# Seven block products in place of eight for the feed-forward up projections, with the products' operands kept at chosen addresses

## The chip, the cores and the metric

The kernel runs on one core of one Trainium2 chip. Its metric is the device time of one execution in microseconds (us), the median of the runs shown. A separate execution was profiled; all rows below come from it.

## What is computed

A block of five parts works on 512 tokens of width 1024: a gated feed-forward, dilated attention mixed with pooling, a second gated feed-forward, a retention layer and a stick-breaking attention layer. The change touches only the two feed-forwards, which differ in their weights alone:

```python
D_MODEL, SEQ, D_FF = 1024, 512, 2816
def swiglu(x, w1, w3, w2):
    return (jax.nn.silu(x @ w1) * (x @ w3)) @ w2

h = h + 0.5 * swiglu(rms_norm(h, ffn1_norm[l]), ffn1_w1[l], ffn1_w3[l], ffn1_w2[l])
...  # attention and pooling
h = h + 0.5 * swiglu(rms_norm(h, ffn2_norm[l]), ffn2_w1[l], ffn2_w3[l], ffn2_w2[l])
```

All inputs and outputs are float32.

## The kernel before, in words

Activations are held transposed: a chunk is 128 channels on the partitions by 512 tokens. Each engine has its own program, written out by hand in the order in which it runs, and the engines meet on counting semaphores; no scheduler moves anything.

A float32 matrix product is made of three TensorE passes. Weights and activations are split into a rounded part (`w_hi`, `x_hi`, type float32r) and a remainder (`w_lo`, `x_lo`); `passes` (PE, L1806 to L1808) issues hi by hi, hi by lo and lo by hi into one PSUM bank. In the rows a matmul is named out<-moving,stationary; every matmul loads its own 128x128 stationary block.

Weights come in slabs of 16 blocks of 128x128, 2048 columns and 1 MB. SP fetches them into a ring of two (`raw`), in `fetch`, which waits until the slab two earlier has been split. ScalarE (ACT) rounds a slab to `w_hi` and VectorE (DVE) subtracts to get `w_lo`; both do it in `prep`, one slab ahead of TensorE.

A feed-forward has 22 up slabs. Slab j holds chunk j of w1 and of w3, eight blocks each. `pair` runs them into two PSUM banks of `acc` (four banks in all): 2 x 8 x 3 = 48 matmuls with 512 moving columns. It waits for both banks before its first matmul. VectorE then multiplies the first bank by the token scale `rstd` (L1087), ScalarE takes the SiLU (L510), VectorE multiplies by the second bank (L1091), and the two engines split the product into `g_hi` (L512) and `g_lo` (L1022). A bank comes free with L1087, the other with L1091. After the 22 up slabs come 16 down slabs of 11 blocks, two for each of 8 output chunks, whose results are added to `h`.

`rstd` is not folded into the operand: TensorE starts on unnormalised `x`, and the first slabs are scaled afterwards. So at the start of each feed-forward VectorE's reciprocal (`rstd_of`, L1051) stands ahead of the first L1087, while TensorE is already one or two slabs on.

## Time and profile before

| what | value |
|---|---|
| median of 3 runs (lowest, highest) | 1918.72 us (1918.6, 1918.9) |
| the profiled execution's span | 1917.3 us |
| TensorE busy | 1906.2 us, 99% |
| VectorE busy | 1103.7 us, 58% |
| ScalarE busy | 740.7 us, 39% |
| up slabs of a feed-forward | 22, at 10.88 us |

The span runs from the first to the last instruction of the profiled execution; the median is 1.4 us above it. A busy TensorE is a queue without gaps, not TensorE at its peak: a matmul of 512 columns lasts 0.39 us in the rows, but the next starts 0.227 us after it. So matmuls are priced by the distance between starts.

### The profile page before, as it was taken

What the parts mean: (1) busy time and instruction counts of PE and PEld (TensorE: products, weight loads), DVE (VectorE), ACT (ScalarE), POOL (GpSimd) and SP (SyncE); (2) the same over time, 40 slices, a digit from 0 to 9 for tenths busy, and PEclk for the clock granted to TensorE, in tenths of its full rate; (3) what the DMA queues carried; (4) which work ended last, traced back from release to release, by engine and by line L of the source; (5) the groups of instructions that cost most, each with busy time, mean ns of one, the idle gap of its engine ahead of it and who ended that gap; (6) DMA issues with size and microseconds to landing.
All of it is one profiled execution on the core that took longest, in us unless ns stands there. A gap on an engine that the chain in (4) does not pass through costs nothing.

```text
span 1917.3 us, 23951 instructions
## 1 busy us (share of the span) xinstructions
PE 1906.2 (99%) x9261; PEld 1600.6 (83%) x9267; DVE 1103.7 (58%) x1323; ACT 740.7 (39%) x851; POOL 14.5 (1%) x23
## 2 busy tenths in 40 slices
PE   9999999999999999999999999999999999999998
PEld 7888888888888888888888888888888888888886
DVE  6344355678656575343455665455555886666666
ACT  5232233336362333222322343333334654444445
POOL 0000000000000000000000000000000000000000
PEclk9999999999999999999999999999999999999999
DMA  5322223421212322223223322222222122222123
GB/s 186 106 91 90 93 78 104 138 72 58 69 39 105 104 88 96 101 88 109 74 91 105 137 88 88 88 88 78 76 88 88 67 88 69 85 88 87 66 88 88
DMA packets 28360, 173.96 MB, mean 91 GB/s; under 512 B 3360, under 2 KB 4416, under 8 KB 11408
## 3 DMA queue, kind: packets, MB, share of 16 engines
q1 hardware_dynamic: 26432, 167.52, 25.1%
q0 software_dynamic: 1440, 5.10, 1.1%
q8 instruction: 39, 0.64, 0.1%
q10 hardware_dynamic: 432, 0.56, 0.1%
q14 instruction: 17, 0.14, 0.0%
HBM read 169.50 MB, written 3.67 MB: 90 GB/s over the span
## 4 chain that ended last, share of the span: by engine, by line
PE 98%; DVE 1%; DMA 0%; ACT 0%; issue 0%; DVEq 0%; POOL 0%
PE acc L1806 29%; PE acc L1808 29%; PE acc L1807 29%; PE att L1806 2%; PE att L1807 2%; PE att L1808 2%; PE acc L2007 1%; PE acc L2032 1%; DVE rstd L1051 0%; PE att L1922 0%; DMA decay<-in_decay 0%; PE acc L1812 0%; PE acc L1813 0%; PE acc L1814 0%; PE att L2327 0%; PE att L2326 0%
## 5 line engine op out<-in xcount | busy, mean ns | idle before, releaser
L1806 PE MATMUL acc<-x_hi,w_hi 128*128 128x512 f32 x1400 | 548.9, 392 | 0.1
L1808 PE MATMUL acc<-x_hi,w_lo 128*128 128x512 f32 x1400 | 545.2, 389 | 0.0
L1807 PE MATMUL acc<-x_lo,w_hi 128*128 128x512 f32 x1400 | 544.9, 389 | 0.0
L998 DVE TENSOR_TENSOR w_lo<-raw,w_hi 128x2048 fp32r<-128x2048 f32 x163 | 371.6, 2280 | 141.5 <-ACT w_hi L465 136.9
L465 ACT ACTIVATE w_hi<-raw 128x2048 fp32r<-128x2048 f32 x163 | 309.7, 1900 | 114.3 <-PE acc L1808 113.9
L1806 PEld LDWEIGHTS acc<-x_hi,w_hi 128*128 128x128 f32 x1400 | 262.8, 188 | 58.3 <-issue 1.9
L1807 PEld LDWEIGHTS acc<-x_lo,w_hi 128*128 128x128 f32 x1400 | 262.9, 188 | 55.5 <-issue 1.4
L1808 PEld LDWEIGHTS acc<-x_hi,w_lo 128*128 128x128 f32 x1400 | 262.7, 188 | 55.3
L510 ACT ACTIVATE tmp<-tmp 128x512 f32<-128x512 f32 x44 | 27.8, 632 | 288.6 <-DVE tmp L1087 288.6
L1806 PE MATMUL acc<-g_hi,w_hi 128*128 128x512 f32 x352 | 137.1, 390 | 0.0
L1808 PE MATMUL acc<-g_hi,w_lo 128*128 128x512 f32 x352 | 137.0, 389 | 0.0
L1807 PE MATMUL acc<-g_lo,w_hi 128*128 128x512 f32 x352 | 137.0, 389 | 0.0
L1087 DVE TENSOR_TENSOR tmp<-acc,rstd 128x512 f32<-128x512 f32 x44 | 30.4, 692 | 156.3 <-PE acc L1808 156.2
L1806 PEld LDWEIGHTS acc<-g_hi,w_hi 128*128 128x128 f32 x352 | 66.1, 188 | 14.6 <-DVE w_lo L998 1.2
L1808 PEld LDWEIGHTS acc<-g_hi,w_lo 128*128 128x128 f32 x352 | 66.1, 188 | 13.9
L1806 PE MATMUL acc<-w_hi,x_hi 128*128 128x512 f32 (+1 forms) x224 | 77.6, 346 | 0.0
L1807 PEld LDWEIGHTS acc<-g_lo,w_hi 128*128 128x128 f32 x352 | 66.1, 188 | 13.6
L1807 PE MATMUL acc<-w_lo,x_hi 128*128 128x512 f32 (+1 forms) x224 | 76.9, 344 | 0.0
L1808 PE MATMUL acc<-w_hi,x_lo 128*128 128x512 f32 (+1 forms) x224 | 76.9, 343 | 0.0
L1806 PE MATMUL acc<-w_hi,kv_hi 128*128 128x256 f32 x224 | 62.3, 278 | 0.0
L1807 PE MATMUL acc<-w_lo,kv_hi 128*128 128x256 f32 x224 | 62.0, 277 | 0.0
L1808 PE MATMUL acc<-w_hi,kv_lo 128*128 128x256 f32 x224 | 62.0, 277 | 0.0
(375 smaller groups left out, 2804.5 us busy)
## 6 DMA issues: line engine op xcount, KB each, us to landing
raw<-in_ffn_up SPq DMA_DIRECT2D x43, 1024.0 KB, 4.7
raw<-in_ret_head SPq DMA_DIRECT2D x24, 1024.0 KB, 4.8
...
```

Source lines behind the costliest of these rows:

```text
L465: nc.scalar.activation(w_hi[:, slot, 0:cols], raw[:, slot, 0:cols], ACT.Copy).then_inc(w_hi_ready, 1)
L510: nc.scalar.activation(t(j), t(j), ACT.Silu).then_inc(fn_ready, 1)
L998: tt(w_lo[:, slot, 0:cols], raw[:, slot, 0:cols], w_hi[:, slot, 0:cols].bitcast(F32), ALU.subtract).then_inc(w_ready, 1)
L1087: tt(t(j), acc[:, u.k % BANKS, :], rstd[:], ALU.mult).then_inc(acc_free, 1)
L1806: mm(dst, still[0], move[0], start=first, stop=False)
L1807: mm(dst, still[0], move[1], start=False, stop=False)
L1808: return mm(dst, still[1], move[0], start=False, stop=last)
L2007: last = nc.tensor.transpose(dst[i // TB][:, P * (i % TB):P * (i % TB) + P], tmp[:, at:at + P], ident[:])
L2032: last = mm(dst, va[:, k_blk, value_slot(g, head)].rearrange("p s d -> p (s d)"), turned_probs[:, k % 2, i].rearrange("p s q -> p (s q)"), ...
```

## The change

Three up slabs of each feed-forward stay as they were. The other 19 take Strassen's scheme (in Winograd's form) on 2x2 blocks: the rows are the chunk of w1 and that of w3, the inner dimension is cut into two halves of four blocks, and the tokens into EARLY and LATE halves of 256. Eight block products of 12 matmuls on 256 columns become seven, so a slab is 84 matmuls of 256 columns in place of 48 of 512.

Four sums of weight blocks are made for each slab. SP fetches the slab in three pieces (1024, 512 and 1024 columns), and a DMA of the POOL queue adds a further 1024 columns from DRAM onto the first piece in SBUF; VectorE makes the other two sums (`add_sums`, `add_sum4`). Four sums of activation blocks (`xt_hi`, `xt_lo`, and one that overwrites a quarter of `x`) are made once for each feed-forward, by VectorE and ScalarE, in `forms_first`, `forms_second` and `forms_third`. The products accumulate in three places of PSUM; ScalarE copies the state of two of them between products (`snap`), TensorE waits for these copies, and VectorE puts the outputs together.

The hidden chunks are taken in two halves of 11: three plain and eight seven-product slabs, the 8 down slabs of the first half, eleven seven-product slabs, the other 8 down slabs. `g_hi` and `g_lo` are half as long, and the room is used by the sums. Small paddings (`to_line_4` to `to_line_6`) set their addresses: modulo 512 bytes `w_hi`, `w_lo`, `x_hi` and `x_lo` lie at 256 as before, the sums of activations at 448, the blocks A12, A22 and S4 (`wc_hi`, `wc_lo`) at 64.

The sizes, and the loads: three on SP's queue and the adding one on POOL's.

```diff
+HALF = FC // 2
+FULL = 3
+SEVENS = (HALF - FULL, HALF)
+QUART = SLAB // PARTS
+SUMMED = slice(2 * QUART, SLAB)
...
+            def fetch_seven(w, again):
+                slot, third = n.k % RING, v.k % RING
+                if again:
+                    sp.wait_ge(pair_free, v.k - 1)
+                else:
+                    sp.wait_ge(w_ready, n.at(1))
+                sp.dma_start(raw[:, slot, SUMMED], w[:, SUMMED]).then_inc(pair_landed[third], 16)
+                sp.wait_ge(w_ready, n.at(1))
+                sp.dma_start(raw[:, slot, QUART:2 * QUART], w[:, 3 * QUART:]).then_inc(raw_landed[slot], 16)
+                if v.k >= RING:
+                    sp.wait_ge(wc_ready, 2 * (v.k - RING) + 1)
+                sp.dma_start(raw_c[:, third, :], w[:, 0:2 * QUART]).then_inc(c_landed[third], 16)
+                n.next()
+                v.next()
...
+            def add_pairs(name, first_slab, v):
+                for half in range(2):
+                    slab = first_slab + (FULL if half == 0 else HALF + DC)
+                    for i in range(SEVENS[half]):
+                        third, slot = v.k % RING, (slab + i) % RING
+                        pool.wait_ge(pair_landed[third], v.landed())
+                        pool.dma_start(raw[:, slot, SUMMED], dram[name][half * SEVENS[0] + i][:, QUART:3 * QUART],
+                                       accum_op=ALU.add).then_inc(added_pair[third], 16)
+                        v.next()
```

ScalarE:

```diff
+            def split_pair():
+                third, slot = v.k % RING, n.k % RING
+                act.wait_ge(added_pair[third], v.landed())
+                act.wait_ge(seg_done, s.at())
+                nc.scalar.activation(w_hi[:, slot, SUMMED], raw[:, slot, SUMMED], ACT.Copy).then_inc(pair_hi_ready, 1)
...
+            def split_sum4():
+                act.wait_ge(sum4_ready, v.k)
+                act.wait_ge(seg_done, s.at())
+                nc.scalar.activation(wc_hi[:, 2 * QUART:], sum4[:], ACT.Copy).then_inc(wc_hi_ready, 1)
...
+            def forms_first(gain):
+                for c in range(TB):
+                    ins = nc.scalar.activation(form_q[:, c, :], h[:, TB + c, LATE], ACT.Copy, scale=gain[:, TB + c:TB + c + 1])
+                ins.then_inc(hi_ready, 1)
+                act.wait_ge(val_ready, val.next())
+                for c in range(TB):
+                    ins = nc.scalar.activation(xt_hi[:, 0, c, :], form_d[:, c, :], ACT.Copy, scale=gain[:, c:c + 1])
+                ins.then_inc(hi_ready, 1)
...
+            def forms_second():
+                act.wait_ge(val_ready, val.next())
+                nc.scalar.activation(xt_hi[:, 1, :, :], form_d[:], ACT.Copy, scale=-1.0).then_inc(hi_ready, 1)
+                split_val(xt_hi[:, 2, :, :], form_q[:])
...
+            def forms_third():
+                act.wait_ge(seg_done, s.at())
+                split_val(x_hi[:, 0:TB, LATE], form_b[:])
...
+            def seven(chunk, first, last):
+                two, one = acc[:, u.k % BANKS, :], acc[:, (u.k + 1) % BANKS, :]
+                split_sum4()
+                if not first:
+                    gate_up()
+                snap(1, t(0)[:, EARLY], two[:, EARLY])
+                if not first:
+                    split_val(g_hi[:, chunk - 1, :], t(4))
+                snap(2, t(0)[:, LATE], one[:, EARLY])
+                if last:
+                    prep()
+                else:
+                    split_pair()
+                snap(3, t(1)[:, EARLY], two[:, EARLY])
+                if not last:
+                    split_one()
+                snap(5, t(1)[:, LATE], two[:, EARLY])
+                if not last:
+                    split_c(6)
+                s.next(PRODUCTS)
+                u.next(2)
```

VectorE (`low_one` and `low_sum4` are like `low_pair` and `low_c`, for the other pieces):

```diff
+            def add_sums():
+                slot, third = n.k % RING, v.k % RING
+                now = raw[:, slot, :]
+                dve.wait_ge(added_pair[third], v.landed())
+                dve.wait_ge(raw_landed[slot], n.landed())
+                tt(now[:, 0:QUART], now[:, 2 * QUART:3 * QUART], now[:, QUART:2 * QUART], ALU.add).then_inc(sum2_ready, 1)
...
+            def add_sum4():
+                slot, third = n.k % RING, v.k % RING
+                dve.wait_ge(c_landed[third], v.landed())
+                dve.wait_ge(sum2_ready, v.k + 1)
+                if v.k:
+                    dve.wait_ge(wc_ready, 2 * v.k)
+                tt(sum4[:], raw[:, slot, 0:QUART], raw_c[:, third, 0:QUART], ALU.add).then_inc(sum4_ready, 1)
...
+            def low_pair():
+                slot = n.k % RING
+                dve.wait_ge(pair_hi_ready, v.k + 1)
+                tt(w_lo[:, slot, SUMMED], raw[:, slot, SUMMED], w_hi[:, slot, SUMMED].bitcast(F32), ALU.subtract).then_inc(pair_free, 1)
...
+            def low_c():
+                third, cols = (v.k - 1) % RING, slice(0, 2 * QUART)
+                dve.wait_ge(wc_hi_ready, 2 * v.k - 1)
+                tt(wc_lo[:, cols], raw_c[:, third, :], wc_hi[:, cols].bitcast(F32), ALU.subtract).then_inc(wc_ready, 1)
...
+            def seven_open():
+                add_sums()
+                add_sum4()
+                low_pair()
+                low_one()
...
+            def forms_first(gain):
+                tt(form_d[:], h[:, 0:TB, EARLY], h[:, 0:TB, LATE], ALU.subtract).then_inc(val_ready, 1)
+                dve.wait_ge(hi_ready, hi.at(2))
+                hi.next(2)
+                for c in range(TB):
+                    stt(xt_lo[:, 0, c, :], form_d[:, c, :], gain[:, c:c + 1], xt_hi[:, 0, c, :].bitcast(F32), ALU.mult, ALU.subtract)
+                for c in range(TB):
+                    ins = stt(form_d[:, c, :], form_d[:, c, :], gain[:, c:c + 1], form_q[:, c, :], ALU.mult, ALU.add)
+                ins.then_inc(val_ready, 1)
...
+            def last_quarter():
+                two = acc[:, u.k % BANKS, :]
+                dve.wait_ge(seg_done, s.next())
+                tt(t(2)[:, LATE], two[:, EARLY], rstd[:, LATE], ALU.mult).then_inc(acc_free, 2)
+                u.next(2)
...
+            def gate_up():
+                dve.wait_ge(fn_ready, fn.next())
+                tt(t(4), t(2), t(3), ALU.mult).then_inc(val_ready, 1)
...
+            def seven(chunk, first, last):
+                if not first:
+                    last_quarter()
+                if not last:
+                    add_sums()
+                if not first:
+                    gate_up()
+                low_c()
+                low_sum4()
+                if not first:
+                    low(g_lo[:, chunk - 1, :], t(4), g_hi[:, chunk - 1, :])
+                if not last:
+                    add_sum4()
+                if last:
+                    prep()
+                else:
+                    low_pair()
+                    low_one()
+                one = acc[:, (u.k + 1) % BANKS, :]
+                dve.wait_ge(seg_done, s.at(4))
+                dve.wait_ge(snap_ready, SNAPS * snaps.k + 1)
+                tt(t(2)[:, EARLY], t(0)[:, EARLY], att[:, snaps.k % BANKS, EARLY], ALU.add).then_inc(dve_step, 1)
+                dve.wait_ge(snap_ready, SNAPS * snaps.next())
+                tt(t(3)[:, LATE], t(0)[:, LATE], t(1)[:, LATE], ALU.subtract)
+                dve.wait_ge(dve_step, step.next())
+                tt(t(2)[:, EARLY], t(2)[:, EARLY], rstd[:, EARLY], ALU.mult)
+                dve.wait_ge(seg_done, s.at(6))
+                tt(t(3)[:, EARLY], one[:, EARLY], t(1)[:, EARLY], ALU.subtract)
+                s.next(6)
...
+            def ffn(gain, next_gain, weights=None, by_class=False, begun=False):
+                for j in range(FULL):
+                    if j == FULL - 1:
+                        seven_open()
+                    elif not begun:
+                        prep()
+                    if j == 0:
+                        rstd_of()
+                        forms_first(gain)
+                    if j == 1:
+                        forms_second(gain)
```

TensorE:

```diff
+            def product(dst, still, move, first, done=seg_done):
+                for c in range(TB):
+                    ins = joint(dst, (still[0][:, c * BLK:(c + 1) * BLK], still[1][:, c * BLK:(c + 1) * BLK]),
+                                (move[0][:, c, :], move[1][:, c, :]), first and c == 0, c == TB - 1)
+                ins.then_inc(done, 1)
...
+            def seven(first):
+                pe.wait_ge(w_ready, n.at(RING + 1))
+                slot = n.k % RING
+                n.next()
+                s2, a11, s1, s3 = ((w_hi[:, slot, QUART * k:QUART * (k + 1)], w_lo[:, slot, QUART * k:QUART * (k + 1)]) for k in range(4))
+                a12, a22, s4 = ((wc_hi[:, QUART * k:QUART * (k + 1)], wc_lo[:, QUART * k:QUART * (k + 1)]) for k in range(3))
+                b11, b21, b22, t4 = ((x_hi[:, rows, cols], x_lo[:, rows, cols]) for rows, cols in
+                                     ((slice(0, TB), EARLY), (slice(TB, DC), EARLY), (slice(TB, DC), LATE), (slice(0, TB), LATE)))
+                t1, t2, t3 = ((xt_hi[:, k, :, :], xt_lo[:, k, :, :]) for k in range(3))
+                two, one = bank(), bank()
+                snap, third = SNAPS * v.k, 2 * v.k
+                v.next()
+                product(two[:, EARLY], a11, b11, True)
+                if first:
+                    pe.wait_ge(forms_ready, first)
+                product(one[:, EARLY], s3, t3, True)
+                pe.wait_ge(snap_ready, snap + 1)
+                product(two[:, EARLY], s2, t2, False)
+                pe.wait_ge(wc_ready, third + 1)
+                product(att[:, (v.k - 1) % BANKS, EARLY], a12, b21, True)
+                pe.wait_ge(snap_ready, snap + 3)
+                product(two[:, EARLY], s1, t1, False)
+                if first:
+                    pe.wait_ge(forms_ready, first + 1)
+                product(one[:, EARLY], a22, t4, False)
+                pe.wait_ge(wc_ready, third + 2)
+                pe.wait_ge(snap_ready, snap + 4)
+                product(two[:, EARLY], s4, b22, False)
...
+                pair()
+                for half in range(2):
+                    for i in range(SEVENS[half]):
+                        seven(forms if half == i == 0 else None)
+                    op.next(HALF)
+                    for c in range(DC):
                         dst = bank()
...
+                        w = slab()
+                        for k in range(HALF):
+                            if c == 0 and k in (0, HALF - 1):
+                                pe.wait_ge(op_ready, op.at(-1 if k == 0 else 0))
+                            last = passes(dst, w(k), (g_hi[:, k, :], g_lo[:, k, :]), k == 0, k == HALF - 1)
+                        last.then_inc(seg_done, 1)
```

At the start of the first feed-forward VectorE stands as follows before the change, from the reciprocal to the second slab's work (L1087, L1091 and L1022 are the three steps on a slab's result):

```order
L1051 RECIPROCAL rstd<-tmp 128x512 [waits fn_ready]
L1087 TENSOR_TENSOR tmp<-acc,rstd 128x512 [waits seg_done,att_free]
L1091 TENSOR_TENSOR tmp<-tmp,acc 128x512 [waits fn_ready,seg_done]
L1022 TENSOR_TENSOR g_lo<-tmp,g_hi 128x512 [waits hi_ready]
L1087 TENSOR_TENSOR tmp<-acc,rstd 128x512 [waits seg_done]
```

and so after it, at the same place (L1359, L1363 and L1180 are the same three steps):

```order
L1209 RECIPROCAL rstd<-tmp 128x512 [waits fn_ready]
L1283 TENSOR_TENSOR form_d<-h 128x1024 [waits att_free]
L1287 SCALAR_TENSOR_TENSOR xt_lo<-form_d,gains,xt_hi 128x256 [waits hi_ready]
L1287 SCALAR_TENSOR_TENSOR xt_lo<-form_d,gains,xt_hi 128x256 x3
L1289 SCALAR_TENSOR_TENSOR form_d<-form_d,gains,form_q 128x256 x4
L1359 TENSOR_TENSOR tmp<-acc,rstd 128x512 [waits seg_done]
L1363 TENSOR_TENSOR tmp<-tmp,acc 128x512 [waits fn_ready,seg_done]
L1180 TENSOR_TENSOR g_lo<-tmp,g_hi 128x512 [waits hi_ready]
L1294 SCALAR_TENSOR_TENSOR form_q<-h,gains,form_q 128x256 x4
L1297 SCALAR_TENSOR_TENSOR xt_lo<-form_d,xt_hi 128x1024 [waits hi_ready]
L1299 SCALAR_TENSOR_TENSOR form_b<-h,gains,form_d 128x256 x4
L1180 TENSOR_TENSOR xt_lo<-form_q,xt_hi 128x1024 [waits hi_ready]
```

Nine instructions now stand between the reciprocal and the first step on slab 0, and ten between slab 0's last step and slab 1's first.

On the same engine an up slab inside the loop is these steps before the change (rows that only set registers stand between them):

```order
L998 TENSOR_TENSOR w_lo<-raw,w_hi 128x2048 [waits w_hi_ready]
L1086 ISA
L1087 TENSOR_TENSOR tmp<-acc,rstd 128x512 [waits seg_done]
L1089 REGISTER_ALU
L1091 TENSOR_TENSOR tmp<-tmp,acc 128x512 [waits fn_ready,seg_done]
```

and a seven-product slab these, from the end of the slab before it to the assembly of its own result, which one further row (L1344, 128x256) ends:

```order
L1310 TENSOR_TENSOR tmp<-acc,rstd 128x256 [waits seg_done]
L1245 TENSOR_TENSOR raw<-raw 128x512 [waits raw_landed1,added_pair0]
L1315 TENSOR_TENSOR tmp<-tmp 128x512 [waits fn_ready]
L1270 TENSOR_TENSOR wc_lo<-raw_c,wc_hi 128x1024 [waits wc_hi_ready]
L1274 TENSOR_TENSOR wc_lo<-sum,wc_hi 128x512 [waits wc_hi_ready]
L1180 TENSOR_TENSOR g_lo<-tmp,g_hi 128x512 [waits hi_ready]
L1253 TENSOR_TENSOR sum<-raw,raw_c 128x512 [waits wc_ready,sum2_ready,c_landed0]
L1258 TENSOR_TENSOR w_lo<-raw,w_hi 128x1024 [waits pair_hi_ready]
L1263 TENSOR_TENSOR w_lo<-raw,w_hi 128x1024 [waits w_hi_ready]
L1338 TENSOR_TENSOR tmp<-tmp,att 128x256 [waits snap_ready,seg_done]
L1340 TENSOR_TENSOR tmp<-tmp 128x256 [waits snap_ready]
L1342 TENSOR_TENSOR tmp<-tmp,rstd 128x256 [waits dve_step]
```

VectorE's four steps have become thirteen, and the split of A12 and A22 (L1270), for which TensorE's fourth product waits, stands behind the gate product (L1315) of the slab before.

## Rows read from the trace of the kernel before

**Rows 1.** The page: span, busy time by engine, chain that ended last.
```profile
span 1917.3 us, 23951 instructions
...
PE 1906.2 (99%) x9261; PEld 1600.6 (83%) x9267; DVE 1103.7 (58%) x1323; ACT 740.7 (39%) x851; POOL 14.5 (1%) x23
...
PE 98%; DVE 1%; DMA 0%; ACT 0%; issue 0%; DVEq 0%; POOL 0%
```
**Rows 2.** Window of up slabs: us; PE, PEld, DVE, ACT, POOL; clock, DMA, GB/s.
```profile
31.00:250.00 219.00, 219.00 (x968) 181.31 (x968) 89.04 (x83) 62.53 (x62) 0.00 (x0) 1.00 0.26 91
```
**Rows 3.** An up slab, timeline: start, length, engine, line [idle before <-releaser].
```profile
138.88 0.39 PE L1808 MATMUL acc<-x_hi,w_lo 128*128 128x512 f32 x1
...
139.31 0.69 DVE L1087 TENSOR_TENSOR tmp<-acc,rstd 128x512 f32<-128x512 f32 x1 [3.83 <-PE acc L1808]
140.77 0.69 DVE L1091 TENSOR_TENSOR tmp<-tmp,acc 128x512 f32<-128x512 f32 x1 [0.77 <-ACT tmp L510]
...
150.19 0.69 DVE L1087 TENSOR_TENSOR tmp<-acc,rstd 128x512 f32<-128x512 f32 x1 [3.83 <-PE acc L1808]
...
140.04 0.63 ACT L510 ACTIVATE tmp<-tmp 128x512 f32<-128x512 f32 x1 [6.88 <-DVE tmp L1087]
141.60 0.63 ACT L512 ACTIVATE g_hi<-tmp 128x512 f32 x1 [0.93 <-DVE tmp L1091]
```
**Rows 4.** Three unbroken runs of 256-column matmuls: every third (count, ns, first and last start).
```profile
L1806 PE MATMUL acc<-w_hi,kv_hi x32: 276/276/334, 1595.3 to 1605.9; 128*128 128x256 f32 x32
...
L1806 PE MATMUL acc<-w_hi,kv_hi x32: 281/281/283, 1539.5 to 1550.5; 128*128 128x256 f32 x32
...
L1806 PE MATMUL acc<-w_hi,x_hi x32: 277/283/283, 428.2 to 439.3; 128*128 128x256 f32 x32
```
**Rows 5.** Lengths by shape: groups (busy us, mean ns), lines (min/median/max ns), two neighbours.
```profile
L1022 DVE TENSOR_TENSOR sp_lo<-tmp,sp_hi 128x1280 fp32r<-128x1280 f32 x16 | 23.8, 1490 | 20.5 <-ACT sp_hi L923 19.0 <-ACT sp_hi L481 1.3
...
L1233 DVE TENSOR_TENSOR stage<-acc,stage x16: 414/415/416, 462.7 to 560.4; 128x256 fp32r<-128x256 f32 x16
...
L1074 DVE SCALAR_TENSOR_TENSOR sv_lo<-acc,r_tok,sv_hi x32: 473/475/484, 1520.8 to 1865.7; 128x256 fp32r<-128x256 f32 x32
...
L973 ACT ACTIVATE tmp<-y_sb x3: 1061/1062/1062, 1900.0 to 1905.6; 128x1024 f32<-128x1024 f32 x3
...
L633 ACT ACTIVATE stage<-acc x16: 377/378/400, 461.3 to 559.6; 128x256 fp32r<-128x256 f32 x16
...
1012.65 0.69 DVE L1038 TENSOR_TENSOR ssq<-ssq,tmp 128x512 f32<-128x512 f32 x1
1013.25 0.75 DVE L1061 SCALAR_TENSOR_TENSOR x_lo<-h,gain_ret,x_hi  x1
```
**Rows 6.** The first feed-forward's start, timeline.
```profile
25.27 3.34 DVE L1051 RECIPROCAL rstd<-tmp 128x512 f32<-128x512 f32 x1
...
28.65 0.69 DVE L1087 TENSOR_TENSOR tmp<-acc,rstd 128x512 f32<-128x512 f32 x1
...
30.11 0.69 DVE L1091 TENSOR_TENSOR tmp<-tmp,acc 128x512 f32<-128x512 f32 x1 [0.77 <-ACT tmp L510]
...
30.89 0.46 PE L1806 MATMUL acc<-x_hi,w_hi 128*128 128x512 f32 x1
```
**Rows 7.** The second feed-forward's start, timeline.
```profile
732.72 3.35 DVE L1051 RECIPROCAL rstd<-tmp 128x512 f32<-128x512 f32 x1 [2.42 <-ACT tmp L492]
...
740.76 2.29 DVE L998 TENSOR_TENSOR w_lo<-raw,w_hi 128x2048 fp32r<-128x2048 f32 x1 [1.11 <-ACT w_hi L465]
...
738.83 1.90 ACT L465 ACTIVATE w_hi<-raw 128x2048 fp32r<-128x2048 f32 x1
...
746.79 0.39 PE L1806 MATMUL acc<-x_hi,w_hi 128*128 128x512 f32 x1
```
**Rows 8.** DMA issues of 512 KB on the POOL queue: KB, us to landing; the first accumulates.
```profile
result<-y_sb POOLq DMA_DIRECT2D x3, 512.0 KB, 5.6
...
rope_a<-in_rope_a POOLq DMA_DIRECT2D x1, 512.0 KB, 4.0
```

261 lines of the change are left out of this document (170 added, 91 removed).

## Prediction

> **What bounds the kernel now.** I read the page first: TensorE is busy for 1906.2 of 1917.3 us, and the chain that ended last is 98% TensorE [rows 1]. So the time is the sum of matmul distances, and another engine matters only where TensorE would wait for it. Then I read the stretch the change replaces: in 219 us of up slabs VectorE works 89 us and ScalarE 62.5, so there is room for more work beside TensorE, and the granted clock is 1.00 [rows 2]. Then one slab in the timeline: VectorE's first step on a slab comes at 139.31 and on the next at 150.19, so a slab of 48 matmuls takes 10.88 us, 0.227 each [rows 3]. The same rows give the lags between engines. VectorE starts 0.43 us after the start of the last matmul it waits for, that is 0.2 after that matmul's successor starts. ScalarE starts 0.04 to 0.14 after VectorE ends, VectorE 0.10 after ScalarE ends (140.67 to 140.77).
>
> **Term 1, the matmuls.** In 38 slabs (19 in each feed-forward) 48 matmuls of 512 columns become 84 of 256. Three unbroken runs of 256-column matmuls, each with a new stationary block, show the price; 32 of every third matmul span 93 distances [rows 4]. They give (1605.9 - 1595.3)/93 = 0.114 us, 0.118 (1539.5 to 1550.5) and 0.119 (428.2 to 439.3). The first two runs have the stationary operand `kv`, the third `x`, all moving `w`. In the third both operands lie at 256 modulo 512 bytes; `kv` was put at 64, and the change's new operands stand to their partners as `kv` to `w` (64 against 256, 256 against 448). Only the first product (A11 by B11, 12 matmuls) has both at 256. So I take 12 x 0.120 + 72 x 0.114 = 1.44 + 8.21 = 9.65 us for a slab, 1.23 less than 10.88, and 38 x 1.23 = **46.8 us less**. The bounds: all 84 at 0.119 give 10.0 and 33 us less; one interval less, 0.113 for the 72, gives 9.58 and 49 less. The down slabs keep their 16 x 33 matmuls.
>
> **Does VectorE keep up?** The trace has neither this sequence nor 1024 columns. From 0.69 at 512 [rows 3] and 1.49 at 1280 [rows 5], 1024 take 0.69 + 0.80 x 512/768 = 1.22, and 256 take 0.415 [rows 5]. Thirteen instructions: five of 512 (the two sums, the gate product, the splits of S4 and of g) = 3.45; three splits of 1024 = 3.66; five of 256 = 2.08; together 9.19. Back to back each starts 0.09 before its predecessor ends (1012.65 + 0.69 against 1013.25, [rows 5]), so 8.1 to 9.2 us out of 9.65. ScalarE: 3 x 1.06 + 3 x 0.63 + 4 x 0.38 = 6.6.
>
> Waits count too, so I lay the slab out, from TensorE's first matmul at 0 (products start at 0, 1.44, 2.81, 4.18, 5.54, 6.91, 8.28). The last quarter of the slab before ends at 0.2 + 0.42 = 0.62; ScalarE rounds S4 until 0.83 and does the SiLU until 1.4; the gate product runs 1.5 to 2.2, the split of A12 and A22 until 3.3. The fourth product waits for that, at 4.18: 0.9 to spare. The snapshots, each due one product after the one that they copy, end at 2.0, 3.4, 4.75 and 7.5, for products that start at 2.81, 5.54 and 8.28: about 0.8 to spare. The next slab's `w_lo` is done at 7.4, and VectorE's last row, after product six, at 8.9; the next work comes at 9.85. I price all this at nothing. The cover is those 0.8 us; if it is gone, VectorE sets the slab.
>
> **The adding DMA.** Per slab it stands on a loop over two slabs: `low_pair` frees the place, SP loads 512 KB, POOL adds 512 KB, VectorE sums and splits again. The nearest rows are 512 KB in 4.0 us and an adding DMA of 512 KB (to DRAM) in 5.6 [rows 8]. Loop: 4.0 + 0.1 + 5.6 + 0.1 + 5.7 (from `add_sums` to the end of `low_pair` above) = 15.5, or 7.8 a slab, under 9.65. So nothing. SP's other two pieces wait on splits of an earlier slab and hold up no load that is due.
>
> **Term 2, the start of the first feed-forward.** This is where TensorE waits. Before, VectorE follows its reciprocal (25.27 + 3.34) at once with slab 0, ends L1091 at 30.80, and the third slab, which needs both banks of slab 0, starts at 30.89, just in time [rows 6]. Now nine instructions stand between. `form_d` runs 28.65 to 29.87; ScalarE's four quarters (0.38) end at 31.4; eight VectorE instructions of 256 with a scalar (0.475 [rows 5], 0.39 back to back) end at 34.65. Slab 0 then: 35.3; SiLU 36.0; L1363 ends at 36.8. The third slab starts at 36.85: **6.0 us late**. Slab 0's split ends at 38.4. Then the second group: 4 x 0.39, one of 1024 (1.2), 4 x 0.39 and a split (1.14) until 43.8; slab 1's three steps, with ScalarE between, until 47.6; `seven_open` (0.61 + 0.61 + 1.14 + 1.14 = 3.5) until 51.05. TensorE has finished the third slab at 47.7: **3.4 late**. Then ScalarE has the third slab's two steps, the rounding of `form_b` and S4 ahead of the first snapshot, which ends at 55.8 in place of 53.9: **1.9**; and VectorE has the third slab's steps, a split and a sum ahead of the split of A12, done at 58.0 against 57.2: **0.8**. Sum 12.1 us. By 62.5 VectorE has caught up.
>
> **Term 3, the start of the second.** The reciprocal ends at 736.07; the same nine push L1363 to 744.3, which the third slab, at 746.79, does not feel [rows 7]. But the third slab's own weights are now split behind it: ScalarE's rounding (1.90) moves from 738.83 to 745, VectorE's 2.29 from 740.76 to 746.9 to 749.2: 2.5 late. From there as above: forms until 754.6, slab 1 until 758.3, `seven_open` until 761.8 against 760.1: 1.7 late; then 1.9 and 0.8. Sum 6.9 us.
>
> The turn between the halves costs nothing: `seven_open` (3.5 us and 1.6 of the down slab's own steps) has a down slab of 33 x 0.227 = 7.5 us beside it.
>
> **The clock.** The clock reads 1.00 where TensorE never stops [rows 2]; no row shows 6 us of idleness in the middle. If it fell to the lower level for the whole third slab, that slab would take 10.9 us more, of which 3.4 are hidden by the wait that follows: at most 7.5 us, and I take 0 to 2. The Trainium skill (TensorE: Matmul & The Clock Gate, HAM oscillation) says that idle gaps of a few microseconds send the clock back to 1.2 GHz; by it part of these 7.5 us is paid. No row here bears on it.
>
> **Sum.** -46.8 + 12.1 + 6.9 = -27.8 on the profiled 1917.3: 1889.5. The median stands 1.4 above the span, so **1891 us**, 1.4% faster.
>
> **Rivals.** (a) The 256-column matmuls run at 0.119 throughout: only 33 us are won, and 33 - 19 = 14 remain: 1905. For it speaks that the same operands `w` and `kv` ran at 0.114 and at 0.118 in different places [rows 4], so the addresses alone do not fix the price. (b) VectorE becomes the bound: at 10% over the lengths above, waits included, a slab takes about 10.1 and 38 x 0.78 - 19 = 11 remain: 1908. (c) The opposite sign: the adding DMA, which VectorE and ScalarE both wait for early in a slab, is late. With L for its time the loop is 9.9 + L, a slab half of it; it binds from L = 9.4, and from 10.9 (a slab of 10.38, which the 19 us of the starts eat up) the kernel is slower than before. At L = 13 a slab takes 11.45: 38 x 0.57 + 19 = 41 us slower, 1959. The row for it is 5.6 us, on an almost empty queue and with DRAM as the target. The Trainium skill (SBUF — State Buffer, SBUF: two separate sides) describes how a DMA issued from GpSimd starves while VectorE holds the port that the two share, which would make L long beside a VectorE that works 85% of the time; it says this of two-port modes, and that two-input `tensor_tensor` work, which is what VectorE does here, was not seen to do it. No row here has such a DMA beside a busy VectorE. (d) The forms cost TensorE little, because ScalarE and VectorE overlap better than I lay them out: half of the 19 us, 1881.
>
> **Chances.** The forecast (1884 to 1898) 0.52; (a) 0.15; (b) 0.08; (c) 0.08; (d) 0.13; smaller mishaps, spread about no change, 0.04. A measurement of this kernel tells 0.2% (3.8 us) from no change: faster 0.86, same 0.04, slower 0.10. The range runs from 1878, just under (d) with the lower matmul price (1879), to 1909, just past (b).
>
> **What would show it.** After: a slab of 84 matmuls in 9.6 to 9.7 us; the third slab of the first feed-forward starting near 36.9 and the first product of 256 columns near 51; gaps of about 2.5 and 1.7 us in the second; no TensorE wait for VectorE or ScalarE in the later seven-product slabs; the adding DMA landing within 7 us. Wrong if the distance of 256-column matmuls is over 0.116, if `raw` sums or `w_hi` wait for the POOL queue's DMA, or if the starts cost under 10 or over 28 us.

## The result and the profile after

| | before | after |
|---|---|---|
| median, us (lowest to highest of 4 runs) | 1918.66 (1918.54 to 1918.9) | 1907.26 (1902.86 to 1909.84) |
| ratio, 95% interval | | 0.9939 (0.9926 to 0.9951) |
| profiled execution: time, span | 1918.7, 1917.3 | 1909.84, 1908.0 |

The change is 11.4 us faster (0.6%), where 27.8 were forecast. The kernel's runs now lie 7 us apart, those of before 0.4. The profiled execution is the longest of the four, so its losses are at the upper end. Times below are of it; the last column of the table further down adds up to its 9.3 us. One execution of e8 (below), at a granted clock of 0.555, took 3120 us and is left out wherever e8 is counted.

The page: TensorE is still busy 98% of the span. The chain that ended last is 57% TensorE [rows 1: 98%], but it could only be followed back to 757.83 us, through the last 60% of the span, so most of the difference is the part that is missing. In the last 60% it now leads through DMAs too.
```profile
span 1908.0 us, 26759 instructions
...
PE 1873.2 (98%) x10629; PEld 1636.7 (86%) x10635; DVE 1300.1 (68%) x1737; ACT 874.1 (46%) x1139; POOL 47.3 (2%) x61
...
PE 57%; DVE 1%; DMA 1%; issue 0%; ACT 0%; DVEq 0%; POOL 0%; ACTq 0%
```
A regular slab of seven products in the timeline: first matmul of the slab, of products two, four and six, and of the next slab.
```profile
73.50 0.28 PE L2092 MATMUL acc<-x_hi,w_hi 128*128 128x256 f32 x1
...
74.94 0.29 PE L2092 MATMUL acc<-xt_hi,w_hi 128*128 128x256 f32 x1
...
77.69 0.28 PE L2092 MATMUL att<-x_hi,wc_hi 128*128 128x256 f32 x1
...
80.48 0.28 PE L2092 MATMUL acc<-x_hi,wc_hi 128*128 128x256 f32 x1
...
83.31 0.28 PE L2092 MATMUL acc<-x_hi,w_hi 128*128 128x256 f32 x1
```
A slab takes 83.31 - 73.50 = 9.81 (before 10.88, [rows 3]). Of the 38 slabs 34 take 9.79 to 9.85 us: no wait of 0.1 us or more in them. The first product (1.44) costs what was forecast, products two and three 2.75 for 24 matmuls (0.1146); six and seven take 2.83 for 24, 0.118, not 0.114. The fourth, like them with A12, A22 or S4 as one operand, runs at 0.118 too, the fifth at 0.115.

What TensorE waits for, over the whole span (us in total, times, longest):
```profile
PE acc L2086 <- DVE tmp L1363: 6.1, 1, 6.1
PE att L2092 <- DVE wc_lo L1270: 5.6, 4, 3.6
PE acc L2092 <- ACT tmp L627: 2.8, 2, 1.4
PE att L2147 <- DVE rstd L1209: 2.4, 2, 1.3
PE acc L2086 <- DVE w_lo L1156: 2.3, 1, 2.3
```
The first and fifth lines are the late third slabs, the third the first snapshots: the starts, as forecast. The second is new: 3.6 us of it stand at 196 us, in the first slab of the second half, where the prediction has nothing. The fourth is new too.

The two starts in the timeline: last matmul before the third slab, its first, and the first of 256 columns.
```profile
30.96 0.39 PE L2088 MATMUL acc<-x_hi,w_lo 128*128 128x512 f32 x1
37.45 0.77 PE L2086 MATMUL acc<-x_hi,w_hi 128*128 128x512 f32 x1 [6.10 <-DVE tmp L1363]
...
51.31 0.39 PE L2092 MATMUL acc<-x_hi,w_hi 128*128 128x256 f32 x1 [0.34 <-DVE w_lo L1263]
...
745.68 0.39 PE L2088 MATMUL acc<-x_hi,w_lo 128*128 128x512 f32 x1
748.39 0.50 PE L2086 MATMUL acc<-x_hi,w_hi 128*128 128x512 f32 x1 [2.32 <-DVE w_lo L1156]
...
761.00 0.32 PE L2092 MATMUL acc<-x_hi,w_hi 128*128 128x256 f32 x1
```
The third slab starts at 37.45 (36.85 was forecast), the first seven-product slab at 51.31 (51). [rows 6, 7] had 30.89 and 746.79.

Windows, with the granted clock third from the right: behind the late third slab, behind the gap at 196 us, behind the second feed-forward's late third slab, a run of regular slabs, and the turn.
```profile
37.45:42.55 5.10, 5.10 (x12) 4.04 (x13) 4.55 (x10) 2.52 (x3) 0.00 (x0) 0.50 0.00 0
...
200.19:206.39 6.20, 6.20 (x29) 6.20 (x30) 4.10 (x6) 0.72 (x2) 0.00 (x0) 0.50 0.59 194
...
749.10:752.51 3.41, 3.41 (x10) 2.63 (x9) 3.41 (x8) 1.06 (x1) 0.00 (x0) 0.50 0.73 198
...
209.00:307.00 98.00, 98.00 (x841) 97.96 (x840) 82.34 (x128) 61.50 (x98) 6.04 (x7) 1.00 0.61 161
172.00:198.00 26.00, 24.55 (x126) 20.85 (x125) 12.39 (x12) 6.29 (x7) 2.58 (x3) 1.00 0.76 184
```
Behind these gaps, 6.5, 3.9 and 2.7 us between the starts of two matmuls, TensorE runs at 0.50 (1.2 GHz) for 5.1, 6.2 and 3.4 us, then at 1.00 again. The Trainium skill (TensorE: Matmul & The Clock Gate, HAM oscillation) says that idle gaps of a few microseconds do this; the trace agrees for these three. Not every such gap does it in the other runs (last section). The queues are busier at the turn (0.76) than among regular slabs (0.61).

The turn in the timeline, four engines: SyncE loads the right half of the second slab, GpSimd issues the DMA that adds to it, VectorE sums it and only then splits A12 and A22 for the current slab, TensorE waits for that.
```profile
192.22 0.28 PE L2092 MATMUL acc<-x_hi,w_hi 128*128 128x256 f32 x1
...
196.28 0.28 PE L2094 MATMUL acc<-xt_hi,w_lo 128*128 128x256 f32 x1
200.19 0.58 PE L2092 MATMUL att<-x_hi,wc_hi 128*128 128x256 f32 x1 [3.63 <-DVE wc_lo L1270]
...
208.65 0.28 PE L2092 MATMUL acc<-x_hi,w_hi 128*128 128x256 f32 x1
...
181.86 0.33 SPq L396 DMA_DIRECT2D raw<-in_ffn_seven  x1
...
189.60 0.85 POOL L494 DMA_DIRECT2D raw<-in_ffn_seven  x1 [8.94 <-DMA raw<-in_ffn_seven]
...
198.31 0.69 DVE L1245 TENSOR_TENSOR raw<-raw 128x512 f32<-128x512 f32 x1 [4.47 <-DMA raw<-in_ffn_seven]
198.91 1.22 DVE L1270 TENSOR_TENSOR wc_lo<-raw_c,wc_hi 128x1024 fp32r<-128x1024 f32 x1
```
From the load's issue to that of the adding DMA 189.60 - 181.86 = 7.74 us pass, and the adding DMA lands 8.6 us later (the view of that one issue):
```profile
DMA to landing us min/median/max: 8.6/8.6/8.6
```
Together that is 16.4 us, where 4.0 + 5.6 were taken from [rows 8]. The slab takes 16.43 us, 6.63 over a regular one: 3.79 of waiting and 2.84 at the lower clock.

VectorE behind the first feed-forward, the split before the change and then the split and the reciprocal after it: the split stands behind a wait for the next stage's constants, which has grown from 1.24 to 3.53 us, and pushes the reciprocal back.
```profile
374.37 2.29 DVE L998 TENSOR_TENSOR w_lo<-raw,w_hi 128x2048 fp32r<-128x2048 f32 x1 [1.24 <-DMA ident_b<-in_ident_b]
...
374.23 2.29 DVE L1156 TENSOR_TENSOR w_lo<-raw,w_hi 128x2048 fp32r<-128x2048 f32 x1 [3.53 <-DMA ident_b<-in_ident_b]
376.44 3.35 DVE L1209 RECIPROCAL rstd<-tmp 128x512 f32<-128x512 f32 x1
```
DMA issues of the last 17 us (the last number is the median to landing): 7.1 us; before, the same two took 5.5.
```profile
result<-y_sb POOLq DMA_DIRECT2D x2, 512.0 KB, 7.1
```

| term, us | forecast | measured, and how |
|---|---|---|
| matmuls of 38 slabs | -46.8 | -41.0 (38 x (10.88 - 9.80)) |
| first start | +12.1 | +11.8: 6.26 late, 2.98 in the third slab, 2.60 in the first of seven |
| second start | +6.9 | +6.7: 2.48, 1.73, 2.53 |
| turns | 0 | +7.7: 6.63 and 1.07 |
| reciprocals behind the two feed-forwards | not seen | +2.2: gaps of 1.73 and 1.47, before 0.45 and 0.51 |
| last store's issue to the end | not seen | +3.3: 7.38, before 4.09 |
| sum | -27.8 | -9.3, and the spans differ by 9.3 |

### The profile page after: what moved, and what is told of

It reads as the page before. It is cut to its first block, busy times and chain, and to the rows that moved or that the text cites. A ratio compares the mean times of both kernels' runs of the same rounds, so it can differ in the third digit from the quotient of the medians.

```text
span 1908.0 us, 26759 instructions
## 1 busy us (share of the span) xinstructions
PE 1873.2 (98%) x10629; PEld 1636.7 (86%) x10635; DVE 1300.1 (68%) x1737; ACT 874.1 (46%) x1139; POOL 47.3 (2%) x61
## 4 chain that ended last, share of the span: by engine, by line
PE 57%; DVE 1%; DMA 1%; issue 0%; ACT 0%; DVEq 0%; POOL 0%; ACTq 0%
PE acc L2086 14%; PE acc L2088 14%; PE acc L2087 14%; PE acc L2092 3%; PE acc L2094 3%; PE acc L2093 3%; PE att L2087 2%; PE att L2088 2%; PE att L2086 2%; DMA raw<-in_ffn_seven 1%; PE att L2092 0%; PE att L2094 0%; PE att L2093 0%; DMA decay<-in_decay 0%; PE att L2641 0%; PE att L2640 0%
## 5 line engine op out<-in xcount | busy, mean ns | idle before, releaser
L1156 DVE TENSOR_TENSOR w_lo<-raw,w_hi 128x2048 fp32r<-128x2048 f32 (+1 forms) x125 | 284.6, 2277 | 78.6 <-ACT w_hi L532 70.4
L2086 PE MATMUL acc<-x_hi,w_hi 128*128 128x512 f32 x792 | 313.9, 396 | 9.8 <-DVE tmp L1363 6.1
L2088 PE MATMUL acc<-x_hi,w_lo 128*128 128x512 f32 x792 | 310.1, 392 | 0.0
L2087 PE MATMUL acc<-x_lo,w_hi 128*128 128x512 f32 x792 | 310.0, 391 | 0.0
L532 ACT ACTIVATE w_hi<-raw 128x2048 fp32r<-128x2048 f32 (+1 forms) x125 | 237.4, 1899 | 128.4 <-PE acc L2088 128.0
L2086 PEld LDWEIGHTS acc<-x_hi,w_hi 128*128 128x128 f32 x792 | 149.7, 189 | 45.6 <-issue 9.1
L2087 PEld LDWEIGHTS acc<-x_lo,w_hi 128*128 128x128 f32 x792 | 149.7, 189 | 32.0 <-issue 1.2
L2092 PE MATMUL acc<-xt_hi,w_hi 128*128 128x256 f32 x456 | 127.7, 280 | 2.8 <-ACT tmp L627 2.8
L2093 PE MATMUL acc<-xt_lo,w_hi 128*128 128x256 f32 x456 | 127.0, 278 | 0.0
L2094 PE MATMUL acc<-xt_hi,w_lo 128*128 128x256 f32 x456 | 126.9, 278 | 0.0
L627 ACT ACTIVATE tmp<-acc 128x256 f32<-128x256 f32 x152 | 58.2, 384 | 81.7 <-PE acc L2094 80.9
```

Source lines behind the costliest of these rows:

```text
L532: nc.scalar.activation(w_hi[:, slot, 0:cols], raw[:, slot, 0:cols], ACT.Copy).then_inc(w_hi_ready, 1)
L627: nc.scalar.activation(dst, src, ACT.Copy).then_inc(snap_ready, 1)
L1156: tt(w_lo[:, slot, 0:cols], raw[:, slot, 0:cols], w_hi[:, slot, 0:cols].bitcast(F32), ALU.subtract).then_inc(w_ready, 1)
L2086: mm(dst, still[0], move[0], start=first, stop=False)
L2087: mm(dst, still[0], move[1], start=False, stop=False)
L2088: return mm(dst, still[1], move[0], start=False, stop=last)
```

## The experiments

Each was timed beside the kernel before, on its chip (1917.9 to 1918.9). "Ratio" is to that kernel, with its 95% interval; after stands at 0.9939.

**e1. The adding DMA left out.**
```diff
-                        pool.wait_ge(pair_landed[third], v.landed())
-                        pool.dma_start(raw[:, slot, SUMMED], dram[name][half * SEVENS[0] + i][:, QUART:3 * QUART],
-                                       accum_op=ALU.add).then_inc(added_pair[third], 16)
-                act.wait_ge(added_pair[third], v.landed())
+                act.wait_ge(pair_landed[third], v.landed())
```


> Leaves out the adding DMA: the right half of each slab keeps what SyncE loaded, so S1 and S3 are not sums. Theory A: the stall at the turn between the halves (3.9 us before the fourth product of the first seven-product slab, 1.08 us in the second feed-forward, and the half clock behind the first, together 7.7 us) comes from the late landing of the adding DMA. Then both gaps are gone, the clock does not fall at 199 us, the time is about 1900, and the runs agree within 1 us, for the 7 us spread of the changed kernel would be that DMA's. Theory B: VectorE's and ScalarE's own work at the turn is the bound, the DMA only the last to be named: a gap of 1 us or more stays, the time is 1905 to 1909. Both expect 9.80 us for a slab of 84 matmuls elsewhere; if the adding DMA also slowed the matmuls, it falls towards 9.65 and the time to 1894.

Measured: 1901.55 (1900.5 to 1902.3), ratio 0.9914 (0.9897 to 0.9931). At 196 us there is no gap, the clock stays at 1.00 from 44 us to the end of TensorE's work, and every slab but the first of each feed-forward takes 9.79 to 9.85. The runs lie 1.8 us apart. Theory A holds for the gap; whether the DMA also makes the spread is not shown (see e9). A slab takes 9.80 without the DMA too, so it does not slow the matmuls. In the waits by line, that for `wc_lo`, 5.6 us in the changed kernel, is down to the two starts:
```profile
PE att L2089 <- DVE wc_lo L1267: 1.2, 2, 0.6
```

**e2. Order at the turn.**
```diff
-                if not last:
+                if not (last or first):
                     add_sums()
...
                 low_c()
                 low_sum4()
+                if first:
+                    add_sums()
```
(and on ScalarE the third snapshot ahead of `split_pair`)

> Only the order changes, in the first seven-product slab of each half: VectorE splits A12, A22 and S4 before it sums the next slab, and ScalarE takes the third snapshot before it rounds the next slab's sums. Theory A1: the late DMA costs so much only because work for the current slab is queued behind its wait. Then the gap of 3.9 us at 196 us goes, the next slab's own splits end about 0.8 us late, the clock stays, and the time is about 1901. Theory A2: the DMA is late for the next slab by as much; the 3.9 us move one slab on, and the clock falls there: 1906 to 1908. At the second feed-forward's turn the gap of 1.08 us is before the second slab, which this order does not touch: it stays in both.

Measured: 1902.94 (1901.5 to 1904.2), ratio 0.9920 (0.9903 to 0.9936); no gap at either turn; the gap of 1.08 us that was expected to stay at the second is gone too. The profile does not prove A1: in this execution the adding DMA had landed before 194.97, where VectorE starts its sum without waiting, so that the old order would have cost little. No run is above 1904.2, where the changed kernel reaches 1909.8; that fits A1 but does not show it (see e9).

**e5. Other loads held back until the piece to be added to has landed.**
```diff
                 sp.wait_ge(w_ready, n.at(1))
+                sp.wait_ge(pair_landed[third], v.landed())
                 sp.dma_start(raw[:, slot, QUART:2 * QUART], w[:, 3 * QUART:]).then_inc(raw_landed[slot], 16)
```


> SyncE holds the two other pieces of a slab (256 and 512 KB) until the piece that the adding DMA waits for has landed. Theory C: that piece takes 5.4 and 7.7 us at the turn in place of 4.0, and the adding DMA 8.6 in place of 5.6, because other pieces are on the way at the same time; alone in front, the second slab's sums land near 193 us in place of 198, no gap is left at the turn and the time is that of e1, 1901 to 1902. Rival D: the adding DMA is slow whatever runs beside it, or the held pieces become the late ones: gaps stay or move to L1253 and L587 (which wait for the 512 KB piece), 1907 or more.

Measured: 1913.96 (1911.3 to 1917.5, 10 runs), ratio 0.9978 (0.9968 to 0.9988): slower than after. The first load at the turn lands in 3.8 us, as theory C has it, but the adding DMA behind it takes 8.6 beside the pieces that were held, the second 9.8; the gap is 3.7 us and the second feed-forward's turn grows to 2.6. Theory C's time (1901 to 1902) fell and rival D's (1907 or more) came: holding back only moves the same bytes.

**e9. A12 and A22 of the second half's first two slabs loaded while the down slabs run.**
```diff
+                    if half == 0:
+                        for i in range(RING):
+                            fetch_c(dram[name + "_seven"][SEVENS[0] + i], v.k + i)
                     with loop(sp, DC // 2 - 1, (n, 2)) as i:
```


> SyncE loads A12 and A22 of the second half's first two slabs (2 x 512 KB) ahead of the third down slab, while the DMA queues are nearly idle (busy 0.28 from 134 to 172 us, 0.83 from 174 to 198). Theory C2: at the turn the queues as a whole are the bound, for the second slab's sums want 3 x 1.8 MB through them in 24 us; with 1 MB less in that stretch the second adding DMA lands 4 us sooner, near 194, the gap at 196 us goes or falls under 1 us, the clock stays, and the time is 1901 to 1903. Rival D: the adding DMA takes 8 to 9 us beside any other load, however much: it still lands near 198, the gap stays at 3 us or more, 1906 to 1908.

Measured: 1902.77 (1901.7 to 1903.9), ratio 0.9918 (0.9903 to 0.9933); no gap at either turn. Here the DMA's part can be read: the adding DMA is issued 187.75 - 182.52 = 5.2 us after the load and takes 5.4, and VectorE's sum starts at 194.53, not 198.31, in place before the split is due. The second slab's load, adding DMA and sum in the timeline:
```profile
182.52 0.33 SPq L401 DMA_DIRECT2D raw<-in_ffn_seven  x1
...
187.75 0.85 POOL L503 DMA_DIRECT2D raw<-in_ffn_seven  x1 [7.51 <-DMA raw<-in_ffn_seven]
...
194.53 0.69 DVE L1254 TENSOR_TENSOR raw<-raw 128x512 f32<-128x512 f32 x1
```
The window of the turn, where the queues' busy share (last but one) falls from 0.76 to 0.55:
```profile
172.00:198.00 26.00, 26.00 (x138) 22.39 (x137) 15.79 (x18) 8.71 (x11) 2.58 (x3) 1.00 0.55 135
```
Time and gap are as theory C2 has them, but one profile does not prove it. The turn was left as it was in e3, e4, e6, e7, e8 and e10 (below), and of these e3, e4, e6 and e7 have no such gap either: their first slab of the second half loses at most 0.2 us. What goes with the gap is the time of the second slab's adding DMA: 8.6 us in the changed kernel, 8.5 in e8 and 8.1 in e10, with waits of 3.8, 3.4 and 2.2 us, and 5.4 to 6.3 in the four without (e9 5.4). The same view as above, for e8 and e3:
```profile
DMA to landing us min/median/max: 8.5/8.5/8.5
...
DMA to landing us min/median/max: 5.4/5.4/5.4
```
In the three slow cases SyncE issues the third slab's first load (189.03 in the changed kernel) before the adding DMA (189.60) or at most 0.5 us after it, in the four others 0.8 us or more after. That the two get in each other's way is an inference from this. The spread of the runs decides nothing either: e3 and e4, with the old turn, lie within 2.3 us, as e9 does.

**e3, e4, e7, e10. The starts.** All put more plain slabs at the head; they differ in where the forms stand.
```diff
-FULL = 3
+FULL = 5
...
                     if j == 0:
                         std_of()
-                        forms_first(gain)
-                    if j == 1:
-                        forms_second()
...
                     nc.scalar.activation(g_hi[:, j, :], t(2 + j % 2), ACT.Copy).then_inc(hi_ready, 1)
                     s.next(2)
                     u.next(2)
+                    if j in (1, 2):
+                        prep()
+                    if j == 1:
+                        forms_first(gain)
+                    if j == 2:
+                        forms_second()
```
This is e10 on ScalarE; VectorE's order is changed alike. `prep()` is the split of the slab due next. e3, e4 and e7 have `FULL = 4`; in e3 the forms stay where they were, in e4 they stand behind the plain slab's steps (j = 0 and 1) without the earlier `prep()`, in e7 `prep()` and `forms_first` are at j = 1, `forms_second` behind `seven_open`, and the first snapshot ahead of the last plain slab's SiLU.

> Four plain slabs in place of three at the head of each feed-forward, the forms where they were. Two more plain slabs cost 2 x 1.08 = 2.2 us. Theory S: the first slab of seven products waits for VectorE's backlog, and 10.9 us more of matmuls let VectorE work it off: the 2.60 and 2.53 us that this slab loses in the two feed-forwards go, the late third slab (6.26 and 2.48 us, and 3.0 and 1.7 behind it at the lower clock) stays: 1907 - 5.1 + 2.2 = 1904. Rival: the backlog is not worked off, the waits in the first slab of seven stay: 1909.5.

> As e3, and both engines make the first two groups of forms behind the plain slab's own steps instead of ahead of them. Theory S: all of the two starts' 18.6 us (11.84 and 6.74) is VectorE's order, and nothing waits for the forms until the first slab of seven products: the third slab starts at 30.9, the clock never falls there, 18.6 less and 2.2 more: 1891. Rival: the forms' 14 us of VectorE work do not fit beside the plain slabs and half of the starts stays: 1900; if the order gives nothing the time is e3's.

> Four plain slabs, and the forms stand where nothing is due behind them: the first group behind the second plain slab's steps and the split of the fourth plain slab, the second group behind the split of the first seven-product slab; ScalarE takes the first snapshot before the fourth plain slab's own steps. Theory S2: the 7.8 us that e4 lost before its fourth plain slab are the split of that slab, queued behind both groups of forms; with this order VectorE has 2.3 + 2.1 + 6.8 + 2.1 + 3.5 + 5.5 us of work between 31 and 54 us, beside 22 us of matmuls, and the starts lose under 3 us in all: 1907.3 - 18.6 + 2.2 + 2 = 1893. Rival: VectorE's steps take longer than laid out, and at least 8 us of waits stay: 1898 to 1901.

> Five plain slabs; the forms stand behind the second and third slabs' steps, each time behind the split of the slab that is due next. e7 showed VectorE's chain end at 58.1 us, because a plain slab's three steps take 3.6 us with ScalarE between (2.1 without), and TensorE had 53.2 us of matmuls. With 10.9 us more it has 64: theory S3 expects no wait before the third product of the first seven-product slab, no half clock at the starts, and only the 1.6 us before that product left: 1907.3 - 18.6 + 4 x 1.08 + 3 = 1896. If waits of the starts come back whatever stands beside them: 1903 or more, as e3, e4 and e7.

Measured: e3 1905.65, ratio 0.9935 (0.9919 to 0.9952); e4 1904.56, 0.9927 (0.9910 to 0.9943); e7 1904.26 (1900.3 to 1907.6), 0.9927 (0.9910 to 0.9945); e10 1900.33 (1895.4 to 1904.6), 0.9904 (0.9887 to 0.9921). With four plain slabs my theories S and S2 fell: what the starts lose moved, it did not go. That e3's time lies near S's 1904 is luck: its first slabs of seven still take 12.05 and 12.42 us, as before, and its profile has no gap at the first turn. In e4 the third slab starts on time, but the fourth loses 7.6 us, since its split stands behind both groups of forms (e4's timeline, TensorE and VectorE):
```profile
50.08 0.80 PE L2088 MATMUL acc<-x_hi,w_hi 128*128 128x512 f32 x1 [7.43 <-DVE w_lo L1157]
...
47.74 2.29 DVE L1157 TENSOR_TENSOR w_lo<-raw,w_hi 128x2048 fp32r<-128x2048 f32 x1
```
In e7 the plain slabs run unbroken and the first slab of seven takes 18.95 and 18.59 us, 17.9 in all over two regular ones: as much as before (18.6). VectorE's chain from the reciprocal to the last form ends at 58.2, where 54 was laid out. From e7's timeline, the first plain slab's three steps and the last form:
```profile
29.07 0.69 DVE L1363 TENSOR_TENSOR tmp<-acc,rstd 128x512 f32<-128x512 f32 x1
30.53 0.69 DVE L1367 TENSOR_TENSOR tmp<-tmp,acc 128x512 f32<-128x512 f32 x1 [0.77 <-ACT tmp L665]
31.92 0.69 DVE L1185 TENSOR_TENSOR g_lo<-tmp,g_hi 128x512 fp32r<-128x512 f32 x1 [0.70 <-ACT g_hi L667]
...
56.98 1.21 DVE L1185 TENSOR_TENSOR xt_lo<-form_q,xt_hi 128x1024 fp32r<-128x1024 f32 x1
```
A plain slab's three steps take 3.5 us, 1.5 of them waits for ScalarE. A start is a backlog of VectorE of some 29 us, and an order can only choose which slab waits for it; five plain slabs (54 us of matmuls) cover it. e10 shows that: up to the first seven-product slab TensorE waits only 1.0 us, and the clock does not fall at either start. The first slabs of seven still lose 2.6 and 2.3 us (12.39 and 12.06), 1.5 and 1.3 of it to the first snapshot. So the starts lose 5.9 us where 3 were laid out, and the waits for the reciprocals are 3.8 us where the changed kernel's are 2.4; the turns (2.2 and 3.4 us of waiting, the clock at 0.50 after the second) cost 7.4, about the changed kernel's 7.7.

**e8. The wait for the constants behind the reciprocal.**
```diff
-            dve.wait_ge(mix_landed, 6 * 16)
...
                                 rstd_of()
+                                dve.wait_ge(mix_landed, 6 * 16)
```
(the same for the second feed-forward)

> Behind each feed-forward VectorE waits for the constants of the next stage after the reciprocal in place of before the split that stands ahead of it. Theory K: the gaps of 1.73 and 1.47 us before the transposes (0.45 and 0.51 in the kernel before) are the constants' 1.0 to 1.5 MB, which now land beside other slabs' loads; with the wait moved both gaps fall to 0.5 and the time by 2.2: 1905. Rival: what follows the reciprocal waits for the constants as long, and TensorE for that: 1907, with a gap a few matmuls later.

Measured: three runs, 1900.1 to 1906.0, ratio 0.9907 (0.9887 to 0.9927). The gap at the first reciprocal is 0.44: the split there now starts at 370.01, and the reciprocal (373.87) no longer waits for it. The gap at the second is gone. Theory K holds for the gaps; the time decides nothing, since the runs lie 5.8 us apart and this profile has the gap at the turn (3.4 us of waiting).

**e6, e12. The price of a matmul.** e6 moves the split of A12 and A22 to 448; e12 is e11 (below) with that padding and one short matmul a slab. e12 does not compute the layer's result; only its times are read.
```diff
-            sb("to_line_6", [P, 16], F32, scope)
+            sb("to_line_6", [P, 112], F32, scope)
```
e12 alone:
```diff
                 pe.wait_ge(snap_ready, snap + 3)
+                mm(one[:, TOK // 2:TOK // 2 + 64], s1[0][:, 0:BLK], t1[0][:, 0, 0:64], start=True, stop=True, skip_group_check=True)
                 product(two[:, EARLY], s1, t1, False)
```


> One padding is 112 columns in place of 16, so that the split of A12, A22 and S4 lies at 448 modulo 512 bytes, not at 64. In the changed kernel the products with them take 0.1175 us a matmul, those of xt (at 448) with w (at 256) 0.114. If the address of the stationary operand sets this price, it changes: at 0.114 the 36 matmuls cost 0.13 us less in a slab (9.67) and 4.8 in all, 1902.5; at 0.120 (x and w, both at 256) 0.09 more, 1910.5. If the address does nothing, the price stays at 0.1175 and the time at 1907.

> e11 with e6's padding (the split of A12 and A22 at 448) and one added matmul of 64 columns, into columns that nothing reads, between the fourth and the fifth product of each slab. In e6 a regular slab takes 9.78: product four runs at 0.1135 a matmul, five to seven at 0.118; where TensorE is held 0.1 us just ahead of the fifth, as in the last slab of a half, five to seven run at 0.1135. Theory P: the price of 256-column matmuls is one of two states that a break in the stream sets, and the break puts the last three products into the short one: the slab takes 9.78 - 36 x 0.0045 + 0.1 = 9.72 or less and the time is 2 to 4 us under e11's 1885.9. Rival Q: the price belongs to the operands (address, bank) and what runs beside them; the added matmul costs its 0.03 to 0.06 us: 9.82 and 1886 to 1888.

Measured: e6 1902.27 (1900.7 to 1908.1), ratio 0.9925 (0.9907 to 0.9943), with no gap at the first turn. Its slab takes 9.78, so that the time meets the expectation's 1902.5 by luck and says nothing of the price. Inside the slab it moved: the fourth product now runs at 0.1135 and the fifth, whose operands did not move, at 0.118. In e6's regular slabs products six and seven take 112.96 - 110.13 = 2.83; in the last slab of a half, whose fifth product begins with a break (a pause between two matmuls) of 0.1 us, the same operands take 132.47 - 129.75 = 2.72 (e6's timeline, the first matmul of product six and what follows product seven):
```profile
110.13 0.28 PE L2092 MATMUL acc<-x_hi,wc_hi 128*128 128x256 f32 x1
...
112.96 0.28 PE L2092 MATMUL acc<-x_hi,w_hi 128*128 128x256 f32 x1
...
129.75 0.28 PE L2092 MATMUL acc<-x_hi,wc_hi 128*128 128x256 f32 x1
...
132.47 0.40 PE L2086 MATMUL acc<-g_hi,w_hi 128*128 128x512 f32 x1
```
e12 makes that break on purpose, and products six and seven take 104.42 - 101.69 = 2.73 in every slab but the last of a half (its timeline, the same two places):
```profile
101.69 0.28 PE L2117 MATMUL acc<-x_hi,wc_hi 128*128 128x256 f32 x1
...
104.42 0.28 PE L2117 MATMUL acc<-x_hi,w_hi 128*128 128x256 f32 x1
```
So the same operands, at the same addresses and within one execution of e6, have two prices: that part of theory P is shown, and Q, by which operands and addresses set the price, falls. What switches the price is shown only in part. e12's break goes with the short one in 30 of its 34 slabs. In its last slab of a half the fifth product begins with a longer break still, and six and seven run at 0.118; in e11, with the old padding, the fifth product of the last slab of a half also begins with a break, of 0.08 us, and they stay at 0.118. What the other engines do beside it is also different in the last slab of a half. The gain is smaller than P had it: the break costs 0.12, a slab takes 9.75, and the time is 1885.28 (1884.6 to 1886.0), ratio 0.9828 (0.9812 to 0.9845), no different from e11's.

**e11. All that helped, together:** e10's start, e2's order, e8's wait, e9's loads; at the start the first snapshot ahead of `forms_third`, and `low_c` ahead of the last plain slab's last step.

> e10's start, e2's order at the turn, e8's later wait and e9's early loads together; and at the start ScalarE takes the first snapshot ahead of the rounding of B's last quarter, VectorE splits A12 and A22 ahead of the last plain slab's own last step. If the terms add up as the runs before had them: 1896 from e10, less 2 for the snapshots, 5 to 7 for the turns, 2 for the reciprocals: 1885 to 1889, with a spread of the runs under 3 us, since nothing then waits for an adding DMA. If the terms overlap (a wait that goes in one place comes back in the next): 1893 or more.

Measured: 1885.89 (1885.3 to 1886.5, 5 runs), ratio 0.9831 (0.9818 to 0.9845): 1.7% faster than before, 21 us faster than the change as it was. The terms add up. Nothing in the feed-forwards waits longer than 1 us, and this is the whole list of TensorE's waits of 0.2 us or more:
```profile
PE att L2261 <- DVE tmp L1425: 1.5, 1, 1.5
PE acc L2117 <- DVE w_lo L1280: 0.8, 1, 0.8
PE acc L2111 <- DVE x_lo L1236: 0.7, 1, 0.7
PE att L2500 <- ACT y_ret L1018: 0.2, 1, 0.2
```
Which of e2's order and e9's loads the turn needs beside the other it does not tell.

## Why the prediction was wrong

**The failed step** in the profiled run is "The turn between the halves costs nothing". It set VectorE's 5.1 us of work against a down slab of 7.5, and left out the way from DRAM: the second slab's right half can only be loaded once a down slab has left its place (181.86), 12 us before VectorE is free for its sum (198.31 less 4.47 of waiting, 193.84). With [rows 8], 9.6 us, that would have held. But from 174 to 198 us the queues carry three slabs' loads, and the two transfers took 16.4. Rival (c) had the mechanism, but priced it as a loop over regular slabs, where it does not bind: there, beside a VectorE that is busy 84% of the time, the adding DMA lands in 6.4 us. The sum at the head of VectorE's queue, and a clock that fell behind the gap, made 7.7 us of it. That TensorE waits there for the adding DMA's landing is shown by e1 and by the seven profiles with the old turn: at the first turn a gap of 2 us or more stands in those three, and only those, where it takes over 8 us. Why it takes so long in some executions is open.

**Term 1 failed in every run.** It was mis-sized by 5.8 us: 9.80 for a slab, not 9.65. "Only the first product has both at 256" is right for that product, but 0.114 for the other 72 was not: half of them, those with A12, A22 and S4, run at 0.118. Rival (a)'s remark, that the same operands ran at 0.114 and 0.118 in [rows 4], was the right reading; e6 shows that the address alone does not set the price, and what does stays open. Without the turn's 7.7 us the profiled run would stand at 1902, as e6's does (1901.93, no gap at the first turn): term 1 and what was not seen (below) miss the range by themselves.

**VectorE keeps up**, as laid out: 34 slabs of 38 have no wait. Rival (b) is out.

**Terms 2 and 3** were right within 0.3 us each, and so was the clock's remark that a slow third slab is hidden by the wait behind it: the forecast 3.4 us before the first seven-product slab became 0.34 of waiting and some 2.6 of slower matmuls. In the second start all of the third slab's 1.73 us is the clock; in e1, whose clock stays at 1.00 there, the slab behind it waits 1.4 instead. But the clock was considered at the starts only; at the turn nothing hides it. Rival (d) is out.

**Not seen:** the reciprocals (+2.2; e8 shows that the wait for the constants makes them late). The last of the first group of constants takes 4.5 us to land where it took 2.6; why is not shown. And the end (+3.3): from the last store's issue to the end of the span e1 takes 6.1 us, e11 6.4, before 4.1. So it is not the adding DMAs of the feed-forwards; what it is stays open.

Of the 18.5 us between forecast and profiled gain these are 7.7, 5.8, 2.2 and 3.3, less 0.5 at the starts. Where the 7 us between runs come from was not shown: the gap at the turn, there in some profiles and not in others, would be enough for it, and without the adding DMA the runs lie 1.8 us apart, in e11 1.2.
